# Three norms whose rows enter the products before they are normalised, and more filler matmuls around the other norms

### Which function is being tuned?

```python
def _layer(x, li, ...):
    xn = _rms(x, norm_mix_g)                      # x * rsqrt(mean(x*x)+EPS) * g, per token
    z = jnp.einsum('btd,dc->btc', xn, w_in)       # many column groups: i_q, i_k, m_v, gates, ...
    ...                                           # mLSTM, sparse and differential attention
    x = x + jnp.einsum('btd,de->bte', merged, w_out)
    xn = _rms(x, norm_ffn_g)
    gu = jnp.einsum('btd,df->btf', xn, w_gate_up)
    g, u = jnp.split(gu, 2, axis=-1)
    return x + jnp.einsum('btf,fd->btd', jax.nn.silu(g) * u, w_down)
```

### What does the change do?

Norms 5, 6 and 7 are deferred. Their first group no longer reads normalised rows: ScalarE makes a raw high part, X times gain (`high_raw`), and VectorE a raw low part (`low_raw`), of each row as soon as that row of X is finished, in tiles of their own (`ffn`, or `ROUND`, a second name for tiles of `POOL`). The sums of squares and the spreading of the factor stand between the matmuls of that group: `beside_row` behind row 0 and row 2. ScalarE copies the spread factor to a tile `S`; all eight full rows, high parts and low parts are then made (`raw_norm`) for the groups behind the first, the low ones all by VectorE. VectorE multiplies the four results of the first group by `S` into `RAWT` (`scaled_out`), ahead of their usual readers, which read `RAWT` (`landed`). The squares of row 6 are now added beforehand at norms 5 and 7 too. Around norms 1 to 4 there are 7 filler matmuls instead of 4 behind the second factor, and 4 more behind the first high x high product. Ahead of norm 0 stand 22 matmuls on a tile of zeros.

```diff
+DEFERRED = (5, 6, 7)
...
-            return 5 if b % 2 else 6
+            return 5 if b % 2 and b not in DEFERRED else 6
...
+        for b in DEFERRED:
+            g = G[first_of(b)]
+            g.raw = b
+            for i, m in enumerate(g.members):
+                m.raw = (b, i)
...
+        def landed(m):
+
+            return RAWT[:, m.raw[1] * T:(m.raw[1] + 1) * T] if m.raw else big[m.banks[0]][:, 0:T]
...
                 before = bank_of.get(b)
-                if before is not None:
+                if before is not None and before.raw:
+                    pe.wait_ge(raw_v.sem, raw_v.at(*before.raw))
+                elif before is not None:
                     pe.wait_ge(s_eva, before.act)
...
                     mm(ps, hi, xh, start=(k == 0), stop=False)
+                    if i == 0 and after_chain(g):
+                        keep_busy(1, 4)
                     wait_x(m, k, True)
...
+                    if m.raw and i % n == n - 1:
+                        beside_row(g.raw, k)
+
+            def beside_row(b, k):
+
+                if k == 0:
+                    use(0, b, "yy")
+                    pe.wait_ge(bnd_v.sem, bnd_v.at(b, "add", 6))
+                    sums_of(b, 0, True, False)
+                    sums_of(b, 7, False, True)
+                if k == 2:
+                    pe.wait_ge(bnd_v.sem, bnd_v.at(b, "dg"))
+                    mm(use(2, b, "s1")[:, 0:T], ones, tile(DG)).then_inc(s_fill[2], 1)
...
             def norm(b):
+                if b in DEFERRED:
+                    return
                 if b == 0:
+                    pe.wait_ge(s_eps, 1)
+                    for _ in range(22):
+                        mm(small[3][:, 0:P], RAWT[:, 0:P], RAWT[:, 0:P])
                     pe.wait_ge(s_ones, 16)
...
-                keep_busy(1, 4)
+                keep_busy(1, 7)
...
+            def raw_norm(b):
+
+                first = begun_pieces(first_of(b))
+                layer, e = use_of(b)
+                gain, l = gain_of(b)
+                dve.wait_ge(s_evd, (last_of(layer, "out") if b % 2 else last_of(layer - 1, "down")).dve)
+                low_raw(b, 7)
+                low_parts(first + AHEAD + 1)
+                was_read(b, "yy")
+                v.reciprocal(col(4, 2), col(2, 2)).then_inc(bnd_v.sem, bnd_v.up(b, "r"))
+                dve.wait_ge(bnd_v.sem, bnd_v.at(b, "r"))
+                diagonals(col(4, 2), tile(DG), bnd_v, b, "dg")
+                low_parts(first + AHEAD + 2)
+                was_read(b, "s1")
+                for n in range(KT + 1):
+                    if n < KT:
+                        v.scalar_tensor_tensor(out=tile(Z + n), in0=X[:, n, :], scalar=par(gain, l, n), in1=S,
+                                               op0=ALU.mult, op1=ALU.mult).then_inc(bnd_v.sem, bnd_v.up(b, "full", n))
+                    if n:
+                        low_x(layer, e, n - 1)
...
+                high_parts(first + AHEAD + 2)
+                bank, read = is_filled(b, "s1")
+                a.activation(S, bank[:, 0:T], ACT.Copy).then_inc(read, 1)
+                for n in range(KT):
+                    act.wait_ge(bnd_v.sem, bnd_v.at(b, "full", n))
+                    a.activation(HH[:, n, :], tile(Z + n), ACT.Copy).then_inc(hh.sem, hh.up(layer, e, n))
+                    if n in (2, 5):
+                        high_parts(first + AHEAD + 2 + n // 2)
```

More of the change, by code:

```diff
@@ L190, in __init__ @@
         self.banks, self.done, self.act, self.dve = [], 0, 0, 0
+        self.raw = None
 class Group:
@@ L371, in two_blocks_kernel, with raw_high, raw_low, low_by_pool @@
         Z, SQS, YSQ, DG, FSG, FVV = 23, 31, 31, 46, 48, 17
+        S, RAWT = tile(22), tile(59, 4)
+        LOW_ROWS = (15, 16, 17, 18, 19, 56, 57, 52)
+        def raw_high(b, k):
+            return ffn[:, k, :] if b % 2 else ROUND[:, k * T:(k + 1) * T]
+        def raw_low(b, k):
+            return ffn[:, 8 + k, :] if b % 2 else ROUND[:, LOW_ROWS[k] * T:(LOW_ROWS[k] + 1) * T]
+        def low_by_pool(layer, e, k):
+            return e != "mrg" and k % 2 == 1 and 2 * layer + (e == "ffn") not in DEFERRED
         def slot(j):
@@ L445, in two_blocks_kernel @@
         hl_v = tally("x_low_dve", [(layer, e, k) for layer in range(LAYERS) for e in ("mix", "mrg", "ffn")
-                                   for k in range(KT) if e == "mrg" or k % 2 == 0])
+                                   for k in range(KT) if not low_by_pool(layer, e, k)])
         hl_g = tally("x_low_pool", [(layer, e, k) for layer in range(LAYERS) for e in ("mix", "ffn")
-                                    for k in range(1, KT, 2)])
+                                    for k in range(KT) if low_by_pool(layer, e, k)])
         fh = tally("ffn_high", [(layer, k) for layer in range(LAYERS) for k in range(FT)])
@@ L500, in norm_dve @@
             if b not in SUMMED:
[L501 removed]
+                return adds + [(b, "r"), (b, "dg")] + [(b, "full", n) for n in range(KT - 1 + (b in DEFERRED))]
             rest = [(b, "x", 0), (b, "mv", 1)]
@@ L534, in fresh, with first_of, is_landed, raw_ahead @@
             return G[n].named("out") or G[n].named("down"), None
+        def first_of(b):
+            return [n for n in range(len(G)) if fresh(n) == (True, b)][0]
+        for b in DEFERRED:
[3 more added lines that the diff above has]
+                m.raw = (b, i)
+        def is_landed(lane, m):
+            if m.raw:
+                lane.wait_ge(raw_v.sem, raw_v.at(*m.raw))
+            else:
+                lane.wait_ge(s_mm, m.done)
+        def landed(m):
+            return RAWT[:, m.raw[1] * T:(m.raw[1] + 1) * T] if m.raw else big[m.banks[0]][:, 0:T]
+        def raw_ahead(n):
+            m = G[n].members[0] if n >= 0 else None
+            return m is not None and m.second and m.label in ("out", "down") and \
+                2 * m.layer + (1 if m.label == "out" else 2) in DEFERRED
         def at_norm(n):
@@ L632, in wait_x @@
                 layer, l = m.layer, m.l
-                if m.label in ("y0", "y1", "y2"):
+                if m.raw:
+                    t = rl_v if low else rh_a
+                    pe.wait_ge(t.sem, t.at(m.raw[0], k))
+                elif m.label in ("y0", "y1", "y2"):
                     b = int(m.label[1])
@@ L1227, in plain_norm @@
             def plain_norm(b, layer, e, gain, l):
-                if b:
-                    dve.wait_ge(s_evd, (last_of(layer, "out") if b % 2 else last_of(layer - 1, "down")).dve)
                 for i in range(KT + 2):
@@ L1801, in settle @@
             def settle(n, low=0):
+                if G[n].raw is not None:
+                    for m in G[n].members:
+                        scaled_out(m)
                 for m in G[n].members:
@@ L1902, in high_parts, with high_raw, raw_norm @@
                     next_high[0] += 1
+            def high_raw(b, k):
+                gain, l = gain_of(b)
+                a.activation(raw_high(b, k), X[:, k, :], ACT.Copy, scale=par(gain, l, k)).then_inc(
+                    rh_a.sem, rh_a.up(b, k))
+            def raw_norm(b):
+                layer, e = use_of(b)
+                first = begun_pieces(first_of(b))
+                high_parts(first + AHEAD + 1)
+                bank, read = is_filled(b, "yy")
+                root(col(2, 2), sums_in(bank), D).then_inc(read, 1)
+                high_parts(first + AHEAD + 2)
[6 more added lines that the diff above has]
+                        high_parts(first + AHEAD + 2 + n // 2)
+                if e == "ffn":
+                    a.activation(col(1), eps, ACT.Silu)
             def norm(b):
                 layer, e = use_of(b)
-                ahead = begun_pieces([n for n in range(len(G)) if fresh(n) == (True, b)][0]) + AHEAD
+                if b in DEFERRED:
+                    raw_norm(b)
+                    return
+                ahead = begun_pieces(first_of(b)) + AHEAD
                 if b == 0:
@@ L1920, in norm @@
                     a.activation(col(1), eps, ACT.Sigmoid)
-                if e == "ffn" and layer > 1:
-                    a.activation(col(1), eps, ACT.Silu)
                 for n in range(KT):
@@ L1959, in copy_out @@
             def copy_out(m, dst):
-                act.wait_ge(s_mm, m.done)
-                a.activation(dst, big[m.banks[0]][:, 0:T], ACT.Copy).then_inc(s_eva, 1)
+                is_landed(act, m)
+                a.activation(dst, landed(m), ACT.Copy).then_inc(s_eva, 1)
             def token_tiles(m, first):
@@ L1984, in gate @@
                 c = 24 * m.l + m.j
-                a.activation(gate_tile(third, j), big[m.banks[0]][:, 0:T], ACT.Tanh, scale=0.5,
+                a.activation(gate_tile(third, j), landed(m), ACT.Tanh, scale=0.5,
                              bias=HALF[:, c:c + 1]).then_inc(s_eva, 1)
             def token_weights(m):
-                act.wait_ge(s_mm, m.done)
-                bank = big[m.banks[0]]
+                is_landed(act, m)
+                bank = landed(m)
```

51 lines of the change are left out of this document (40 added, 11 removed).

### What did one profiled run look like?

How to read it: one execution, slowest core, us unless ns; L and a number is a source line. 1 busy time by engine, 2 the same in 40 slices (tenths; PEclk the granted TensorE clock), 3 DMA queues, 4 the chain that set the end, 5 groups by cost and what they waited for, 6 DMA issues and landing times.

```text
span 1822.2 us, 36332 instructions
## 1 busy us (share of the span) xinstructions
PE 1777.6 (98%) x14784; PEld 1732.8 (95%) x14784; DVE 1360.8 (75%) x2385; ACT 1053.6 (58%) x1794; POOL 190.7 (10%) x202
## 2 busy tenths in 40 slices
PE   8999999999999999999999999999999999999998
PEld 7999999999999999999999889999999998899998
DVE  6998889867889779876777868655558687676553
ACT  5455666655454657664776575545458756655442
POOL 1012410001002420000211003000002100020000
PEclk9999999999999999999999999999999999999999
DMA  7545546564645536564545634565545464346553
GB/s 284 181 153 186 185 138 201 195 208 135 207 162 179 182 132 199 190 205 164 171 155 161 210 116 140 185 197 192 193 146 199 151 194 159 124 151 202 192 196 105
DMA packets 90341, 320.06 MB, mean 176 GB/s; under 512 B 10528, under 2 KB 12992, under 8 KB 90048
## 3 DMA queue, kind: packets, MB, share of 16 engines
q1 hardware_dynamic: 90176, 317.75, 52.7%
HBM read 310.60 MB, written 1.08 MB: 171 GB/s over the span
## 4 chain that ended last, share of the span: by engine, by line
PE 79%; DVE 13%; issue 3%; ACT 2%; POOL 1%; DMA 1%; SPq 0%; DVEq 0%; ACTq 0%
PE big L590 73%; PE small L590 5%; DVE POOL L1476 4%; DVE L L1114 3%; PE small L589 1%; DVE POOL L1303 1%; ACT H L1895 1%; DVE POOL L1674 1%; POOL POOL L2489 1%; ACT POOL L2275 0%; ACT POOL L2313 0%; PE small L593 0%; DVE POOL L1310 0%; DMA POOL<-POOL 0%; DVE L L1136 0%
## 5 line engine op out<-in xcount | busy, mean ns | idle before, releaser
L590 PE MATMUL big<-HH,H 128*128 128x256 f32 x3344 | 943.2, 282 | 5.8 <-ACT HH L1928 3.8
L590 PE MATMUL big<-HL,H 128*128 128x256 f32 x3344 | 928.8, 278 | 4.1 <-DVE HL L1249 4.0
L590 PE MATMUL big<-HH,L 128*128 128x256 f32 x3344 | 927.5, 277 | 0.0
L1114 DVE TENSOR_TENSOR L<-F,H 128x1024 fp32r<-128x1024 f32 x574 | 703.9, 1235 | 201.6 <-ACT H L1895 200.3
L1895 ACT ACTIVATE H<-F 128x1024 fp32r<-128x1024 f32 x582 | 610.7, 1055 | 208.0 <-PE big L590 198.0
L590 PEld LDWEIGHTS big<-HH,H 128*128 128x128 f32 x3344 | 630.0, 188 | 11.3 <-issue 6.2
L590 PEld LDWEIGHTS big<-HL,H 128*128 128x128 f32 x3344 | 630.2, 188 | 8.1 <-DVE HL L1249 6.2
L590 PEld LDWEIGHTS big<-HH,L 128*128 128x128 f32 x3344 | 629.8, 188 | 0.0
L590 PE MATMUL big<-FH,H 128*128 128x256 f32 x848 | 239.0, 282 | 0.0
L590 PE MATMUL big<-FH,L 128*128 128x256 f32 x848 | 234.8, 277 | 0.0
L590 PE MATMUL big<-FL,H 128*128 128x256 f32 x848 | 234.8, 277 | 0.0
(11 more groups left out here) (236 smaller groups left out, 1773.0 us busy)
## 6 DMA issues: line engine op xcount, KB each, us to landing
F<-in_stream SPq DMA_DIRECT2D x582, 512.0 KB, 3.8
POOL<-POOL SPq DMA_DIRECT2D x32, 128.0 KB, 3.9
POOL<-head_rows SPq DMA_DIRECT2D x8, 256.0 KB, 4.9
X<-in_x SPq DMA_DIRECT2D x2, 512.0 KB, 4.5
POOL<-POOL SPq DMA_DIRECT2D x16, 64.0 KB, 2.9
out_x<-X SPq DMA_DIRECT2D x1, 1024.0 KB, 3.9
POOL<-in_decay SPq DMA_DIRECT2D x1, 768.0 KB, 10.9
POOL<-POOL SPq DMA_DIRECT2D x8, 96.0 KB, 4.5
```

The costliest lines, as they stand in the source:

```text
L590: return pe.e.matmul(out_, lhsT, rhs, start=start, stop=stop)
L1114: v.tensor_tensor(L[:, j % NR, :], F[:, j % NF, :], H[:, j % NR, :].bitcast(F32), ALU.subtract).then_inc(s_lo, 1)
```

### How long did it take before?

| what | us |
|---|---|
| median of 3 runs | 1826.71 (1823.53 to 1828.19) |
| the profiled execution, its time | 1823.89 |
| its span, first to last instruction | 1822.2 |
| TensorE busy in it | 1777.6 (98%) |
| VectorE busy | 1360.8 (75%) |
| ScalarE busy | 1053.6 (58%) |
| mean granted TensorE clock | 0.998 |

### What did the forecast say?

TensorE, busy 98% of the span, was taken as the bound, so gains come only where it stands still or works for nothing. Terms 7.7 + 3.4 + 0.9 = 12.0 us off 1823.89 gave 1811.9, taken as 1813, range 1806 to 1821.

### Did it help?

Faster: a run takes 0.56% less time than it did.

The changed kernel takes 1814.82 us (median; 1812.42 to 1817.66), the kernel before 1825.12 on the same chip: a ratio of 0.9944, 95% interval 0.9931 to 0.9956. The forecast was 1813, range 1806 to 1821. Run once more beside other kernels it took 1812.53 against 1825.09: 0.9933 (0.9917 to 0.9949). The profiled execution has a span of 1812.8 us, 9.4 less than the earlier trace rows.

A forecast was written before the change was run, and what follows sets the result against it.

The forecast's parts named there:

- The deferred norms: Norms 5 to 7: raw rows remove sums, filler and waits on TensorE; 12.5 us less new waits leaves 7.7 us gained.
- The wait at the end of the group: End of each deferred first group: TensorE waits for banks until VectorE multiplies the results; 1.2, 1.6, 1.2 us.
- The waits for the diagonal: Ahead of the spread factor: TensorE waits 0.1 us at norm 6 and 0.35 at norms 5 and 7, 0.8 in all.
- the slow first step: First to second product of a plain norm's group: about 0.25 us too long, rounded to 0.4 with the sums' operand change.
- what stays: TensorE work left at each deferred norm: two sums of 0.36 us and the spread factor of 0.54, 1.26 in all.
- Beside GpSimd: Deferred norms: VectorE makes all eight low rows at 0.40 to 0.43 us each, instead of 0.76 beside a GpSimd row.
- The rival that ended slower: Deferred norms: 20 VectorE operations behind each factor take 0.76 us each, 21.6 us more, 1833.5 us; chance 0.03.
- The chain norms: Behind norms 3 and 4: new fillers cover TensorE's waits and remove both clock falls, 1.7 us each, 3.4 gained.
- the rule of the Trainium skill: Chain norms: the clock falls behind long data waits, so these two short waits bring none; sum 8.6 instead of 12.0.
- The start: Ahead of norm 0: 22 matmuls of zeros let the first eight sums take 0.9 us instead of 1.84; 0.9 gained.
- VectorE keeps ahead: Deferred norms: row operations overlap enough that no bank is waited for, 1807 us; chance 0.13.
- the clock falls anyway: Clock still falls behind norms 3 and 4 (+3.4 us) and behind three new waits (+5.1): 1815 to 1820.4; chance 0.20.

The follow-up runs named there:

- low_rows_shared: The changed kernel with GpSimd making the four odd low rows at the deferred norms again: 1812.69 us, ratio 0.9936 to the kernel before.
- deferral_alone: The changed kernel without its added fillers at the chain norms and without the 22 matmuls ahead of norm 0: 1814.07 us, ratio 0.9954 to the kernel before.
- no_deferral: The changed kernel with no norm deferred, only the fillers and the matmuls ahead of norm 0 new: 1822.28 us, ratio 0.9985 to the kernel before.
- none_ahead: The changed kernel with results multiplied earlier, GpSimd's zeros later, no fillers behind chain norms' first product, no matmuls ahead of norm 0: 1808.81 us, ratio 0.9917.
- sixteen_ahead: The changed kernel with results multiplied earlier, GpSimd's zeros later, no fillers behind chain norms' first product, 16 matmuls ahead of norm 0: 1807.70 us, ratio 0.9909.

### Why was the prediction right?

- **The deferred norms**: 7.7 forecast, 8.5 in the changed kernel and 8.7 alone. The wait at the end of the group is there, for the reason given, and 0.3 shorter at each norm than forecast (0.89, 1.29, 0.89 against 1.2, 1.6, 1.2). The waits for the diagonal (0.8 in the sum) didn't come. With them gone the sum would have been 12.5 - 3.1 = 9.4; the 0.9 that lacks lies on TensorE: I rounded the slow first step from 0.25 up to 0.4, 0.45 us at three norms, and priced what stays from single records (eight sums took 0.81, 1335.92 to 1336.73, not 0.72, and records behind sums and factor are slower). How the 0.9 divides isn't measured.
- **Beside GpSimd**: that the change spares VectorE an operation of 0.76 was wrong in its consequence: GpSimd's rows would have cost nothing (low_rows_shared). The rival that ended slower rested on the same price and was far off.
- **The chain norms**: 3.4 forecast, 3.2 between the two profiles (1.6 each). But I read a chance event as a fixed one: deferral_alone kept its clock at 1.00 with the same waits open, and so did norms 1 and 2 of the trace that I read. That the term came out near its forecast is luck: my profile happened to hold two falls. Over ten executions the fillers, with the matmuls at the start, are worth 2.5 us (no_deferral). By the rule of the Trainium skill that I weighed (TensorE: Matmul & The Clock Gate, "HAM oscillation — how this bites in real kernels") the fillers give nothing. no_deferral speaks against that with its 0.9985 (0.9975 to 0.9994).
- **The start**: this term failed. 0.9 was forecast and -0.4 is there at norm 1. The sums do run at 0.11 a record and the first product is 0.68 earlier, but I took an earlier first product for an earlier end without asking who is late next: GpSimd's low row (1.79 us, in part because GpSimd itself was 1.3 us later in this execution), and behind it VectorE in retention, which waits for transfers. Whether the start gives anything over many executions stays open: the medians of none_ahead and of the kernel with 22 matmuls differ by 0.4 us, too little to tell.
- **Not in the sum**: a fall behind a longer wait of retention, 1.9 us together in this one execution. With it the parts make the 9.4 measured (8.5 + 3.2 - 1.9 - 0.4), against 12.0 forecast.

The shares of the rivals: "VectorE keeps ahead" came true only when the results were moved; "the clock falls anyway" did in part, at a place that it didn't name, and in no profile behind the new waits of 0.89 to 1.29.

What stays open: why the transfers ahead of retention land up to 3 us later in one execution than in another, and what besides an idle stretch it takes for the clock to fall.

### What carries over to other kernels?

When a factor is applied behind a product instead of ahead of it, the bank isn't free until the product has been multiplied: put that multiplication ahead of whatever the next group needs late. Here three lines in another place were worth 3.4 us, all of the new waits for banks. A start that is made faster pays only up to the next engine that is late; look for it ahead of time on every queue, GpSimd's setup work and the transfers that VectorE waits for included. When a wait differs from profile to profile, follow the engine that is waited for back to its own last wait. And a clock fall seen in one profile is one draw: look for the same waits elsewhere in the trace, and compare times and granted clocks over many executions, before giving it a price.

### What did the runs show of the hardware?

- A fall of the clock costs 1.6 us here (190.99 against 189.37 between norms 3 and 4); in none_ahead it lasts twice as long (granted clock 0.66 over 500 to 510 us, against 0.83 in the changed kernel). It comes behind idle times of 0.61 and 0.95 at two norms of an execution and not at two others. Of the 28 waits in retention, five of the seven of 1.91 us and more brought a fall during them or right behind (1.91, 1.95, 2.55, 3.62, 3.93), two did not (2.16, 3.03), and none of the 21 of 1.75 and less did.
- 44 records of matmuls ahead of norm 0 took 6.66 to 8.13 us: the time from the first one until the records run at the faster pace differs by more than 1 us from one execution to the next.
- Two operations of GpSimd on its parameters took 0.50 us with no piece of VectorE beside them (before) and 1.14 beside one (the changed kernel).
- VectorE could start on the four transfers ahead of retention 4.1 us after the first was issued in none_ahead (42.31 to 46.42), and 8.1 us after it in sixteen_ahead (41.31 to 49.38).
